# Four moves of small operations in a fused two-block network: a norm placed later, a mean by spread sums, one copy on VectorE, context tiles interleaved

### What does this kernel compute?

```python
# first layer: the two mixers' outputs are normalized by head and projected together
h = rmsnorm(h_f + h_b, norm_g) ; out1 = h * sigmoid(o)             # mLSTM branch, 8 heads of 64
p = softmax(s1) - lam * softmax(s2) ; out2 = rmsnorm(p @ v_all)     # differential attention, 4 heads of 128
u, u_ctx = modulate(x, adaln(c)), modulate(ctx, adaln(c_ctx))       # what both mixers read, made in the head
# second layer: gated pointwise, depthwise convolution of width 31, then over the 1024 channels
def layernorm(x, g, b):
    mu = jnp.mean(xf, axis=-1, keepdims=True)
    var = jnp.mean(jnp.square(xf - mu), axis=-1, keepdims=True)
    return (xf - mu) * lax.rsqrt(var + EPS) * g + b
# silu, a second pointwise projection, a residual; then modulate and the router
gates = softmax(top_2(tokens @ router_w))                           # 8 experts, 256 tokens of 1024
```

### What was edited?

Four edits. In the first layer the mLSTM branch's norm is added after the fourth turn of the attention loop and no longer ahead of the loop. In the convolution the eight row sums become `spread_sum` (ones as the stationary operand, the tile as the moving one, the sums in every partition at once), and `center` becomes `center_spread`, which subtracts the mean from there in one fused operation; the square sums then have a fixed bank. In the router one of four copies of transposed rows goes to VectorE, behind the small operations on the gates. In the head the context tiles stand at other places of ScalarE's order.

```diff
--- before.py
+++ after.py
@@ center_spread @@
-                         (total,)) for h in quarters]
-            total.release = moved[-1]
+                         () if total is None else (total,)) for h in quarters]
+            if total is not None:
+                total.release = moved[-1]
             rows = squares(add, x, sq, [(t,) for t in moved])
+            if total is None:
+                rows.banks = (SUM_BANKS[1] + 1,)
@@ head, ScalarE @@
+                context_after = {4: (0, 1), 5: (2, 3, 4), 6: (5,), 7: (7,)}
                 for k in range(MOD_FIRST):
+                    if k == MOD_FIRST - 1:
+                        context_tile(k - 1)
                     for q in quarter:
                         act.wait_ge(q, k + 1)
                     nc.scalar.activation(part[:, k, :], PS[:, k % 4, 0:2 * P], ACT.Copy).then_inc(part_copied, 1)
-                    if k >= 2:
-                        context_tile(k - 2)
-                for k in range(MOD_FIRST - 2, MOD_FIRST):
-                    context_tile(k)
+                    for i in context_after.get(k, ()):
+                        context_tile(i)
@@ first layer @@
         head_out(NH - 1)
-        h_normed = norm_chain(Hm.rearrange("p t h d -> p (t h) d"), 16, 64, sq0, st0, n_done[NH - 1])
         for i in range(len(jobs) + 2):
...
             if 0 <= i - 2 < len(jobs):
                 values0(i - 2)
+            if i == 3:
+                h_normed = norm_chain(Hm.rearrange("p t h d -> p (t h) d"), 16, 64, sq0, st0, n_done[NH - 1])
             if i == 7:
                 diff_norm(slice(0, 3), done["out", 5])
@@ convolution @@
         for i, k in enumerate(summed_tiles[:-1]):
-            row_sum(add, YT[:, k, :], i, tapped[k])
+            spread_sum(add, YT[:, k, :], i, tapped[k])
         conv_sum(ND + 2, apart[2])
-        row_sum(add, YT[:, 7, :], KT - 1, tapped[7])
+        spread_sum(add, YT[:, 7, :], KT - 1, tapped[7])
...
-        first_rows = center(add, YT, sqx, None, EPS)
+        first_rows = center_spread(add, YT, sqx, None, EPS)
@@ router @@
-        for half in range(2):
-            for t in range(TT):
-                def turned(bank, chunk, t=t, half=half):
-                    return [(bank[:, k * P:(k + 1) * P], UX[:, 4 * half + k, t * P:(t + 1) * P], ident, True, True) for k in range(4)]
-                add(None, turned, "act", lambda act, bank, link, t=t, half=half: nc.scalar.activation(
-                    UTM[:, t, 4 * half:4 * half + 4, :], bank[:, 0:512].rearrange("p (k c) -> p k c", k=4), ACT.Copy),
-                    tuple(normed[4 * half:4 * half + 4]), turn=True)
+        def turn_rows(t, half, engine):
+            to = UTM[:, t, 4 * half:4 * half + 4, :]
+
+            def copied(eng, bank, link):
+                rows = bank[:, 0:512].rearrange("p (k c) -> p k c", k=4)
+                return nc.scalar.activation(to, rows, ACT.Copy) if engine == "act" else eng.tensor_copy(to, rows)
+            add(None, lambda bank, chunk: [(bank[:, k * P:(k + 1) * P], UX[:, 4 * half + k, t * P:(t + 1) * P], ident, True, True) for k in range(4)],
+                engine, copied, tuple(normed[4 * half:4 * half + 4]), turn=True)
+        turn_rows(0, 0, "act")
+        turn_rows(1, 0, "act")
+        turn_rows(0, 1, "act")
         in_order(lambda e: e.tensor_scalar(G1, G2, 1.0, None, ALU.add), (powered,))
...
         in_order(lambda e: e.tensor_tensor(GA[:, :, 0:8], F1, F2, ALU.add))
+        turn_rows(1, 1, "dve")
         project("pw2", OUT_CH, tasks)
```

### What did one profiled run look like?

How to read it: one execution, slowest core, us unless ns; L and a number is a source line. 1 busy time by engine, 2 the same in 40 slices (tenths; PEclk the granted TensorE clock), 3 DMA queues, 4 the chain that set the end, 5 groups by cost and what they waited for, 6 DMA issues and landing times. The chain is left out here.

```text
span 1875.2 us, 42037 instructions
## 1 busy us (share of the span) xinstructions
PE 1765.0 (94%) x17663; PEld 1418.1 (76%) x17663; DVE 808.2 (43%) x2222; ACT 399.7 (21%) x1124; POOL 0.5 (0%) x5
## 2 busy tenths in 40 slices
PE   7999897899998987999999999999897999999997
PEld 4677576788886866689878888777765888788876
DVE  4756653587885943111111010111112456635574
ACT  3332333100003533100001000000002322333233
POOL 0000000000000000000000000000000000000000
PEclk8999999899998977999999999999998999999998
DMA  9722433499995422899999999999996344024400
GB/s 389 280 108 82 157 134 114 170 360 363 367 362 216 157 93 88 332 419 419 360 419 419 418 373 383 359 419 419 418 416 279 114 181 156 24 113 180 158 1 24
DMA packets 68929, 480.16 MB, mean 256 GB/s; under 512 B 7424, under 2 KB 10752, under 8 KB 10880
## 3 DMA queue, kind: packets, MB, share of 16 engines
q1 hardware_dynamic: 68736, 477.40, 64.3%
HBM read 476.32 MB, written 1.05 MB: 255 GB/s over the span
## 5 line engine op out<-in xcount | busy, mean ns | idle before, releaser
L528 PE MATMUL PS<-sb_U,sb_ring 128*128 128x256 f32 (+1 forms) x1456 | 361.6, 406 | 3.0 <-ACT sb_U L709 1.5
L528 PEld LDWEIGHTS PS<-sb_U,sb_ring 128*128 128x128 f32 x1456 | 276.7, 192 | 78.3 <-issue 43.3
L821 PE MATMUL PS<-sb_U,sb_ring 128*128 128x256 f32 x704 | 156.1, 384 | 4.1 <-PEq L259 4.1
L821 PEld LDWEIGHTS PS<-sb_U,sb_ring 128*128 128x128 f32 x704 | 134.9, 193 | 25.2 <-issue 6.9
L378 DVE SCALAR_TENSOR_TENSOR sb_arena<-sb_ring,sb_cs,sb_arena 128x256 f32<-128x256 f32 x280 | 135.8, 485 | 10.0
L528 PE MATMUL PS<-sb_YT,sb_ring 128*128 128x256 f32 (+1 forms) x608 | 128.2, 365 | 6.2 <-DVE sb_YT L2652 3.2
L1882 PE MATMUL PS<-sb_ring,sb_arena 128*64 128x256 f32 x1008 | 128.8, 383 | 0.6 <-ACT sb_arena L2135 0.6
L1824 PEld LDWEIGHTS PS<-sb_arena,sb_ring 128*64 128x64 f32 x3072 | 116.1, 136 | 9.1 <-issue 6.4
L1824 PE MATMUL PS<-sb_arena,sb_ring 128*64 128x98 f32 (+3 forms) x3072 | 121.7, 238 | 1.4 <-issue 0.8
L528 PEld LDWEIGHTS PS<-sb_YT,sb_ring 128*128 128x128 f32 x608 | 104.4, 199 | 21.9 <-issue 10.4
L528 PE MATMUL PS<-sb_ring,sb_U 128*128 128x256 f32 x448 | 104.2, 390 | 4.8 <-ACT sb_U L709 4.0
(11 more groups left out here) (391 smaller groups left out, 2125.6 us busy)
## 6 DMA issues: line engine op xcount, KB each, us to landing
sb_ring<-stream SPq DMA_DIRECT2D x370, 1024.0 KB, 8.9
sb_arena<-stream SPq DMA_DIRECT2D x80, 1024.0 KB, 15.0
sb_consts<-consts SPq DMA_DIRECT2D x1, 1774.5 KB, 26.7
sb_U<-ctxT SPq DMA_DIRECT2D x1, 1024.0 KB, 7.0
sb_XT<-xT SPq DMA_DIRECT2D x1, 1024.0 KB, 8.8
out<-sb_XT SPq DMA_DIRECT2D x8, 128.0 KB, 2.1
sb_small<-small SPq DMA_DIRECT2D x1, 292.0 KB, 2.8
sb_consts<-consts SPq DMA_DIRECT2D x1, 129.0 KB, 2.7
```

The costliest lines, as they stand in the source:

```text
L528: ins = pe.transpose(o, l, r) if t.turn else pe.matmul(o, l, r, start=s, stop=e)
L821: ins = pe.matmul(PS[:, m % 4, h * T:(h + 1) * T], w[:, h, kt, :], src[:, kt, :], start=(kt == 0), stop=(kt == KT - 1))
```

### How fast was the old version?

| what | value |
|---|---|
| median time (lowest to highest of 3) | 1878.01 us (1874.93 to 1879.0) |
| the profiled execution: its own time, its span | 1877.34 us, 1875.2 us |
| mean granted clock of TensorE | 0.963 of full speed |
| TensorE matmul busy | 1765.0 us (94%) |
| TensorE weight load busy (beside matmul) | 1418.1 us (76%) |
| VectorE busy | 808.2 us (43%) |
| ScalarE busy | 399.7 us (21%) |
| DMA, mean | 256 GB/s |

### Faster or slower?

The kernel needs nearly the same time, 0.48% less.

| | before | after |
|---|---|---|
| median time (lowest to highest) | 1878.01 us (1874.93 to 1882.38) | 1868.25 us (1865.28 to 1872.35) |
| span of the profiled execution | 1875.2 us | 1866.3 us |
| mean granted clock of TensorE | 0.963 | 0.970 |
| TensorE matmul busy | 1765.0 us | 1754.8 us |
| VectorE busy, ScalarE busy | 808.2 us, 399.7 us | 808.4 us, 399.4 us |

The ratio after to before is 0.9952, with a 95% interval of 0.9939 to 0.9964: faster by about 9 us. What changed is how long TensorE waits and at which clock it multiplies.

What follows compares the result with a forecast made beforehand. The prediction took TensorE to bound the kernel (busy 94% of the span); first layer -5.6, convolution -2.2, head +0.5 and router 0 summed to -7.3 us, giving 1870.7 us, range 1866.0 to 1876.5.

Steps and rivals of the forecast that it cites:

- The norm's old place: First layer: without the norm ahead of the first row maximum, 5.6 us of TensorE's 6.48 us wait go.
- The clock behind the wait: First layer: TensorE runs slower after idling; an estimated 1.5 us gained in the transposes and the projection behind them.
- The norm's new place: First layer: the moved norm holds up the fourth pair's difference, an estimated 1.5 us of new wait.
- The convolution: Convolution's row sums and mean: fewer, wider matmuls, small operation and spreading matmuls gone, fused subtraction slightly longer; sum -2.2 us.
- The head: Head: TensorE's 1.82 us wait mostly goes, but the last part's copy stands behind context tile 6; net +0.5 us.
- The router: Router: TensorE's transposes pace the four copies, so who does the last one changes nothing; 0 us.
- The slower outcome that it allowed for: Near 1882 us, if the moved norm kept its whole cost, slow clock included, and head's last copy came 4 us later.

### Why was the prediction right, and where its steps missed?

The prediction was 1870.7 us, faster than the 1878.01 us before; measured were 1868.25 us, ratio 0.9952 (0.9939 to 0.9964). Two edits make the gain, in parts of like size. The norm moved alone gave 1873.64 us, ratio 0.9968 (0.9954 to 0.9982). The convolution's mean changed alone gave 1871.80 us, ratio 0.9963 (0.9951 to 0.9976). The head's edit alone gave a ratio of 1.0000 (0.9987 to 1.0013), and the router's copy shows no gain in the trace. The main cause of the first half is a wait of TensorE that fell from 6.48 to 0.88 us when the norm left the head of VectorE's and ScalarE's queues; of the second half it is TensorE's clock, which no longer falls to half during the convolution's sums.

**The norm's old place: right.** The prediction read the chain ahead of TensorE's first transposes of probabilities and said that 4.3 us of the norm and a table load of 1.28 us would leave it, 5.6 us together. Measured were 5.62 us from the last mLSTM head's first small operation on VectorE to the transposes. The two parts show apart: ahead of the exponential the chain moved by 4.93 us against the kernel before, behind it by 6.21 us (both with 0.58 us from ahead of this stretch), and the difference of 1.28 us is the exponential's table, which nothing had thrown out any more. The Trainium skill, page "ScalarE: Activation LUTs", section "What ACT_TABLE_LOAD costs", gives about 1283 ns for a load and a further drain of about 1380 ns at every switch; the trace agrees on the load (1.28 us), while the drain does not show here: taking the switch away moved what followed by 1.28 us, and in the kernel before the load for the norm's square root began 0.02 us behind the end of the activation ahead of it (199.65 and 199.67 us).

**The clock behind the wait: right, a little small.** The prediction estimated 1.5 us, because transposes right after the long idle time took 1.11 us where they take 0.60 us elsewhere. Measured were 1.82 us; the granted clock was 0.50 before, from the transposes at 208.76 us to 212.5 us, and is 1.00 now.

**The norm's new place: mechanism right, size too small.** The prediction estimated 1.5 us of new wait where the norm now stands, ahead of the fourth pair's difference. The wait at the fourth pair's transposes cost 1.41 us as foreseen. Another 0.72 us were not foreseen: a little later twelve matmuls, the third pair's values and the sixth pair's scores, took 2.94 us in place of 2.22 us. ScalarE was behind there, since the fifth pair's exponentials came late and the table that the square root had thrown out was loaded again ahead of them (1.28 us). Together 2.1 us; the stretch from that head's first small operation to the projection behind the fifth pair's transposes became 5.33 us shorter, against a predicted 5.6 us.

**The convolution: the term that was mis-sized.** The prediction said -2.2 us: about 1 us fewer in the sums, 1.5 us for the small operation and the spreading matmuls, and 0.3 us back for a longer fused subtraction. Measured from the last convolution copy to the next projection were -4.60 us, of which the projection's slow start gives 0.6 us back. The sums, from their first matmul to the last tile's convolution sum, went from 4.25 to 3.19 us; from there to the shift (the subtraction of the mean on VectorE) from 4.55 to 2.30 us; from the shift to the projection from 9.10 to 7.81 us. The step that failed is that it priced the small operations behind the sums as if the clock stayed what it was. In the trace before, the clock fell to 0.50 in the one-column matmuls although TensorE had no gap there, and everything behind ran slow. With wide matmuls added beside the unchanged one-column sums the clock stayed at 1.00, the piece up to the shift fell from 4.55 to 3.17 us with no operation taken away, and 6.65 us of added work lengthened the stretch by only 3.71 us; about 0.4 us of the difference are weight loads that lay beside wide matmuls and not the clock.

So 1.38 us of the 2.25 us up to the shift are the clock, and 0.87 us are what was removed, where 1.5 us were predicted. The 1.29 us behind the shift go with the clock too, 0.93 and not 0.50, with nothing removed there (with the wide matmuls added the clock was 0.50 again behind the shift, so for this part the evidence is the kernel after and the one with the convolution alone changed, and why the clock holds there is open): the same square sums take 2.42 us and not 2.86, their two turning steps 0.58 and 0.71 us and not 1.01 and 1.22.

The sums themselves came out at 3.26 us as predicted (about 3.3), for a reason other than that of the prediction. It counted matmuls, 14 in place of 28. At the full clock the one-column sums would take about 3.1 us, 28 times the 0.112 us from start to start that they show ahead of the clock's fall (0.213 us behind it), which is no more than the wide ones take; the gain in the sums is the clock's. And the fused subtraction is no longer than the plain one: 2.48 us for four, before and after.

**The head: no cost measured, and the reason wrong.** The prediction said +0.5 us, because the last part's copy would come later. With the edit alone that copy started at 34.40 us and before at 35.87 us, so earlier and not later, and the last context tile came 2.0 us earlier, at a clock that stayed up (the last groups of sixteen matmuls took 1.07 us, before 1.93 us). None of it counted, since the next stage's first matmul waited 3.30 us for a chunk of weights and began at 38.72 us, before at 38.90 us, while the DMA queues were full in both traces (a share of 1.01 and 1.02 from 35 to 38.7 us). What the step missed is that the stream of weights sets when the first layer starts; the trace before showed the first layer's first weight load as released by that stream too, 1.53 us after its last work.

**The router: right, as far as the trace shows; no run has this edit alone.** Zero was predicted because TensorE's transposes pace the four copies; the last copy starts 3.77 us after the first transpose in both kernels, and on VectorE takes 0.69 us and not 0.60 us.

**The slower outcome that it allowed for.** It was to come if the norm cost at its new place all that it cost before and the head's last copy came 4 us later; the norm costs 2.1 us there, and the copy came earlier. Its price, near 1882 us, leaves out the 2.2 us that the prediction gave the convolution, which neither condition touches: by its own terms it would have been near 1880 us.

The sum of the measured pieces, -5.33 and -4.0 us, is -9.3 us; the span fell by 8.9 us. That the two agree so well is in part luck, for where no edit acts the two traces drift as well: 1.55 us longer after between these two stretches (granted clock 0.96 before, 0.95 after), 1.23 us shorter from the second projection's first output to the router (0.82 and 0.87).

### What carries over to other kernels?

Where TensorE waits for a chain over other engines, list everything that stands ahead of that chain in those engines' orders; what is not needed until later can move behind it, but a function with another table takes its reload along to the new place. Price small operations behind a stretch of TensorE by the granted clock of that stretch, and look there even when TensorE is fully busy: the gain in the sums themselves lay where TensorE had no idle time, so the idle stretches alone do not show all that a change can win. Before gaining time in a stage, ask whether the next one can start earlier, or whether its weights land only then.

### What did the runs show of the hardware?

TensorE's granted clock fell from 2.4 to 1.2 GHz (1.00 to 0.50) in a stretch in which it multiplied without a gap, by one column at a time with a new stationary operand each; with 256 columns against one stationary operand, or with such matmuls between the one-column ones, it stayed at 1.00. The Trainium skill, page "TensorE: Matmul & The Clock Gate", part "The HAM clock gate", says that "the default state is throttled, and activity releases the throttle"; the trace agrees where TensorE had waited 6.48 us (0.50 at the transposes behind the wait, 1.00 again from 212.5 us), and adds a fall without a wait: 2.00 us busy of 2.00 us in one-column matmuls at a clock of 0.50.

When the clock comes back varies from one execution to the next. The same page calls the count of slow matmuls at a start run-variable, and the traces agree. In the first layer's first projection, between 42 and 44 us, the granted clock was 1.00 before and 0.50 after, and in three kernels whose head is that of before it was 0.59 (the norm alone), 0.69 (the convolution alone) and 0.50 (wide matmuls added); with the head's edit alone it was 0.87. The first output of that stage came 1.10 us later after the change than before (48.61 and 47.51 us). As the kernel with the wide matmuls and the old head has it at 48.51 us, this is no effect that can be put down to the edit in the head.
